# Latent decode loop: order of TensorE's and ScalarE's work within a step changed

### Which function is being tuned?

```python
c_all   = concatenate([gather_pages(cache_c, page_table), c])        # 256 latents a position
kpe_all = concatenate([gather_pages(cache_kpe, page_table), kpe])    # 32 rotary values
logits = (einsum('bthc,bsc->bhts', q_lat, c_all) + einsum('bthr,bsr->bhts', q_pe, kpe_all)) * MLA_SCALE
p = softmax(logits)
o = einsum('bhts,bsc->bthc', p, c_all)
```

### Which lines change?

On TensorE, step k's order becomes tiles 0, 1, 2, transposes of the probabilities of step k-1, tile 3, weighted sums of step k-1, logits of step k. On ScalarE it becomes copy of tile 0, exponent of step k-1, copy of tile 2, copy of the probabilities of step k-1, pxT of step k. The last step's exponent, transposes and sums follow the loop. VectorE's and GpSimd's programs stay as they are. The removed lines, which are the same operations in the old order, are in the listing above.

```diff
 # TensorE; cache_tile, turn_probabilities and sum_latents hold the old operations and waits
+                    for k in range(STEPS):
+                        half = k // G
+                        for j in range(3):
+                            cache_tile(k, j)
                         if k:
...
+                            turn_probabilities(k - 1)
+                        cache_tile(k, 3)
                         if k:
...
+                            sum_latents(k - 1)
+                        pe.wait_ge(cx_ca, 3 * k + 3)
+                        pe.wait_ge(cx_cd, 2 * k + 2)
...
+                        mm.then_inc(sx_ps, 1)
+                    turn_probabilities(STEPS - 1)
+                    sum_latents(STEPS - 1)
 # ScalarE; copy_tile, exponent and copy_probabilities likewise
+                    for k in range(STEPS):
+                        copy_tile(k, 0)
                         if k:
...
+                            exponent(k - 1)
+                        copy_tile(k, 2)
+                        if k:
+                            copy_probabilities(k - 1)
+                        act.wait_ge(cx_ps, 4 * k + 4)
+                        nc.scalar.activation(pxT[:, :, :].rearrange("p j n -> p (j n)"), PS[3][:, 0:512], ACT.Copy)\
+                            .then_inc(cx_ca, 1)
+                    exponent(STEPS - 1)
+                    copy_probabilities(STEPS - 1)
```

More of the change, by code:

```diff
@@ L2362, in _, with cache_tile @@
                     mm.then_inc(lat_pe, 1)
-                    for k in range(STEPS + 1):
-                        half = k // G
-                        if k < STEPS:
+                    def cache_tile(k, j):
+                        i = (4 * k + j) % NCX
+                        turn = (4 * k + j) // NCX + 1
+                        pe.wait_ge(cx_sem[i], cx_base[i] + 32 * turn)
+                        bank = j % 2
+                        if k == 0 and j == 1:
+                            pe.wait_ge(lat_dve, 3)
+                        if 4 * k + j >= 2:
+                            pe.wait_ge(cx_ca if bank == 0 else cx_cd, 2 * k + j // 2 + (k if bank == 0 else 0))
+                        for c in range(2):
+                            for s in range(4):
+                                nc.tensor.transpose(PS[bank][:, 512 * c + P * s:512 * c + P * s + P],
+                                                    cx[:, i, KV * s + P * c:KV * s + P * c + P], ident)
+                        mm = nc.tensor.transpose(PS[3][:, P * j:P * j + P], px[:, i], ident)
+                        mm.then_inc(cx_ps, 1)
@@ new lines, in turn_probabilities, with sum_latents @@
+                    def turn_probabilities(k):
+                        pe.wait_ge(sx_exp, k + 1)
+                        for s in range(4):
+                            mm = nc.tensor.transpose(PS[2][:, 512 + P * s:512 + P * s + P], prob[:, P * s:P * s + P], ident)
+                        mm.then_inc(sx_pt, 1)
+                    def sum_latents(k):
+                        pe.wait_ge(sx_ptc, k + 1)
+                        if k >= 1:
+                            pe.wait_ge(sx_o, k)
+                        for s in range(4):
@@ L2366, in _ @@
                             for j in range(4):
                                 i = (4 * k + j) % NCX
[L2368 to L2380, removed]
-                        if k:
[L2382 to L2399, removed]
@@ L2400, in _ @@
-                        if k:
[L2401 to L2410, removed]
+                                mm = nc.tensor.matmul(PS[3][32 * j:32 * j + 32, 512:512 + KV], probT[:, s, 32 * j:32 * j + 32],
+                                                      cx[:, i, KV * s:KV * s + KV], start=s == 0, stop=s == 3,
+                                                      tile_position=(0, 32 * j))
@@ new lines, in sum_latents @@
+                        mm.then_inc(sx_pv, 1)
+                    for k in range(STEPS):
+                        half = k // G
+                        for j in range(3):
+                            cache_tile(k, j)
+                        if k:
+                            turn_probabilities(k - 1)
+                        cache_tile(k, 3)
+                        if k:
+                            sum_latents(k - 1)
+                        pe.wait_ge(cx_ca, 3 * k + 3)
+                        pe.wait_ge(cx_cd, 2 * k + 2)
+                        for s in range(4):
+                            for j in range(4):
+                                nc.tensor.matmul(PS[2][32 * j:32 * j + 32, P * s:P * s + P], qp4[:, s, 4 * half + j, :],
+                                                 pxT[:, j], start=s == 0, stop=False, tile_position=(0, 32 * j),
+                                                 skip_group_check=True)
+                        for c in range(2):
+                            for j in range(4):
+                                mm = nc.tensor.matmul(PS[2][32 * j:32 * j + 32, 0:512], qlS[:, c, 4 * half + j, :], cxT[:, j, c],
+                                                      start=False, stop=c == 1, tile_position=(0, 32 * j),
+                                                      skip_group_check=True)
+                        mm.then_inc(sx_ps, 1)
@@ new lines, in copy_tile, with exponent @@
+                    def copy_tile(k, j):
+                        act.wait_ge(cx_ps, 4 * k + j + 1)
+                        nc.scalar.activation(cxT[:, j].rearrange("p c n -> p (c n)"), PS[0][:, :], ACT.Copy).then_inc(cx_ca, 1)
+                    def exponent(k):
+                        half, g = k // G, k % G
+                        act.wait_ge(sx_max, k + 1)
+                        nc.scalar.activation(corr[:, k:k + 1], top[:, half, g:g + 1], ACT.Exp, bias=ntop[:, k:k + 1])
+                        nc.scalar.activation(prob[:, :], PS[2][:, 0:512], ACT.Exp, bias=ntop[:, k:k + 1],
+                                             accum_out=part_sum[:, k:k + 1]).then_inc(sx_exp, 1)
@@ new lines, in copy_probabilities @@
+                    def copy_probabilities(k):
+                        act.wait_ge(sx_pt, k + 1)
+                        nc.scalar.activation(probT[:, :, :].rearrange("p s n -> p (s n)"), PS[2][:, 512:1024], ACT.Copy)\
+                            .then_inc(sx_ptc, 1)
+                    for k in range(STEPS):
+                        copy_tile(k, 0)
+                        if k:
+                            exponent(k - 1)
[5 more added lines that the diff above has]
+                            .then_inc(cx_ca, 1)
```

### What did one profiled run look like?

One profiled execution on the slowest core, in us unless ns is written; L12 is line 12 of the kernel. 1 busy time (PEld: TensorE's weight loads), 2 busy tenths in 40 slices (PEclk: granted clock), 3 DMA queues, 4 the chain that ended last, 5 costly groups with the idle time before them and its releaser, 6 DMA issues. The chain is left out here.

```text
span 2880.1 us, 37135 instructions
## 1 busy us (share of the span) xinstructions
PE 2104.6 (73%) x15513; PEld 1793.1 (62%) x15513; DVE 1037.9 (36%) x1748; ACT 685.8 (24%) x1186; POOL 286.9 (10%) x298
## 2 busy tenths in 40 slices
PE   4997688873133655314779999787648888799997
PEld 4996577761121323211779999674335557799997
DVE  3622634435085220464333333333312223333332
ACT  3423111111111222100232223232313322322332
POOL 0000000000000016104010011000034530100110
PEclk8998678875555655555889999897769999899999
DMA  5331000011500002003043333220034530433320
GB/s 145 86 89 53 0 1 1 1 15 21 86 26 0 0 22 88 15 1 118 1 131 89 87 87 89 76 67 12 1 99 133 173 124 1 125 88 94 88 74 30
DMA packets 242038, 175.38 MB, mean 61 GB/s; under 512 B 37180, under 2 KB 223313, under 8 KB 241780
## 3 DMA queue, kind: packets, MB, share of 16 engines
q1 hardware_dynamic: 224468, 117.94, 15.4%
q0 software_dynamic: 16896, 54.54, 6.1%
q10 hardware_dynamic: 544, 1.03, 0.1%
HBM read 163.92 MB, written 9.65 MB: 60 GB/s over the span
## 5 line engine op out<-in xcount | busy, mean ns | idle before, releaser
L298 PE MATMUL ps<-x_hi,w_hi 128*128 128x268 f32 x1424 | 299.2, 292 | 85.6 <-DVE w_lo L277 85.4
L298 PE MATMUL ps<-x_lo,w_hi 128*128 128x268 f32 x1424 | 295.7, 289 | 0.0
L298 PE MATMUL ps<-x_hi,w_lo 128*128 128x268 f32 x1424 | 295.0, 289 | 0.0
L277 DVE TENSOR_TENSOR w_lo<-raw,w_hi 128x1024 fp32r<-128x1024 f32 (+1 forms) x192 | 229.2, 1195 | 169.3 <-ACT w_hi L272 169.3
L272 ACT ACTIVATE w_hi<-raw 128x1024 fp32r<-128x1024 f32 (+1 forms) x192 | 197.4, 1030 | 362.4 <-PE ps L298 349.2
L298 PEld LDWEIGHTS ps<-x_hi,w_hi 128*128 128x128 f32 x1424 | 226.5, 192 | 88.2 <-issue 68.3
L298 PEld LDWEIGHTS ps<-x_lo,w_hi 128*128 128x128 f32 x1424 | 227.1, 192 | 0.0
L298 PEld LDWEIGHTS ps<-x_hi,w_lo 128*128 128x128 f32 x1424 | 225.8, 191 | 0.0
L298 PE MATMUL ps<-hid_hi,w_hi 128*128 128x268 f32 x1024 | 210.8, 287 | 0.0
L298 PE MATMUL ps<-hid_lo,w_hi 128*128 128x268 f32 x1024 | 209.6, 286 | 0.0
L298 PE MATMUL ps<-hid_hi,w_lo 128*128 128x268 f32 x1024 | 209.4, 286 | 0.0
(11 more groups left out here) (518 smaller groups left out, 3493.3 us busy)
## 6 DMA issues: line engine op xcount, KB each, us to landing
raw<-in_w_up SPq DMA_DIRECT2D x64, 512.0 KB, 4.0
raw<-in_w_down SPq DMA_DIRECT2D x64, 512.0 KB, 3.9
raw<-in_w_in_ab SPq DMA_DIRECT2D x32, 512.0 KB, 3.8
raw<-in_w_out_ab SPq DMA_DIRECT2D x8, 512.0 KB, 3.9
raw<-in_w_out_c SPq DMA_DIRECT2D x8, 512.0 KB, 4.4
bias_rows<-brow SPq DMA_DIRECT2D x1, 3136.0 KB
band<-bias_rows SPq DMA_DIRECT2D x8, 320.0 KB, 4.9
raw<-in_w_in_c SPq DMA_DIRECT2D x5, 512.0 KB, 3.8
```

Source lines behind the costliest of these rows:

```text
L277: nc.vector.tensor_tensor(w_lo[:, n % NSPLIT, :nk], raw[:, n % NRAW, :nk], w_hi[:, n % NSPLIT, :nk].bitcast(F32), ALU.subtract).then_inc(s ...
L298: mm = nc.tensor.matmul(PS[n % 2][:, 512 * s:512 * s + HALF], w, x[:, k, s * HALF:(s + 1) * HALF], start=a, stop=b)
```

### How long did it take before?

| what | value |
|---|---|
| time, median of 3 runs (lowest to highest) | 2884.05 us (2877.34 to 2889.38) |
| the profiled execution's own time | 2883.02 us |
| its span | 2880.1 us |
| TensorE busy, share of the span | 2104.6 us, 73% |
| the latent decode loop, first transpose to last probabilities | 2129.3 to 2366 us |
| granted TensorE clock, 2173 to 2368 us | 1.00 in each stretch of 13 us |
| from the first to the last exponent (L2446), 15 steps | 2165.1 to 2364.8 us |
| mean of L2445, of L2446's exponent, of its read of the sum | 295, 668 and 191 ns |
| GpSimd busy, 2251 to 2264 us | 6.67 us of 13 |

### Did it help?

Slower: a run takes 1.6% more time than it did.

| what | before | after |
|---|---|---|
| time, median of 8 runs | 2884.71 us (2877.34 to 2889.38) | 2930.19 us (2920.27 to 2934.52) |
| ratio to before, 95% interval | | 1.0156 [1.0139, 1.0173] |
| the profiled execution's own time and span | 2883.02 and 2880.1 us | 2938.66 and 2936.9 us |
| first to last step's maximum (15 steps) | 2163.8 to 2363.5: 199.7 us | 2174.4 to 2416.5: 242.1 us |
| mean step | 13.3 us | 16.1 us |

The kernel became slower by 45.5 us. In the two profiled executions the loop's 15 steps grew by 42.4 us (242.1 less 199.7). Their spans lie 56.8 us apart, but 8.8 us of that arose before the loop, in work that is the same in both: the first gather starts at 2131.44 instead of 2122.62.

A forecast was written before the change was run, and what follows sets the result against it. TensorE was taken to set the loop's pace. 14 steps at 0.97 less 0.4 us save 8.0 us, the last logits come some 1.2 us later: net about 7 of 2884 us, so 2877 us, range 2868 to 2888.

The forecast's parts named there:

- The 0.97 us wait ahead of the logits is filled: TensorE's wait for VectorE's copy of tile 3: the last step's sums fill it, saving up to 0.97 us a step.
- Half of it (0.4 us) is given back because the transposes need the whole array: Next tile's transpose, now following the 32-column logits, must wait for the whole array: 0.4 us a step charged.
- The exponent behind tile 0's copy is just in time: ScalarE's exponent is done at about 2262.1, TensorE's tile 2 at about 2262.2, so no new wait was expected.
- the rival story of the late exponent: Exponent late each step, TensorE idles before the probabilities' transposes: about 6 us lost, 2890 us; slower by over 0.5%: 0.04.
- A step is filled with TensorE's own work at full clock: Latent decode loop: TensorE sets the pace, its own work filling nearly all of the 13.3 us mean step.
- GpSimd has slack, and gets its buffers back earlier: GpSimd, which issues the loop's gathers, has time to spare and gets buffers released earlier; no cost was charged.

### Why was the prediction wrong?

The forecast was 2877 us, some 7 us saved; the kernel took 2930.19 us, 45.5 us more than before.

The main cause: TensorE's work ends later while indirect gathers issued by GpSimd are in flight, and the change moved the gathers to another part of the step, where that costs more. Without gathers in the loop a step takes 10.70 us in the old order and 9.64 us in the new; with them 13.8 and 17.1 on average. So the gathers cost a step 3.1 us before the change and some 7.5 us after it. Moving only the gathers in the old order, by one wait on GpSimd, took that kernel to 2927.92 us, 1.0131 [1.0114, 1.0148] of before, close to the change's own 1.0156 [1.0139, 1.0173].

Point by point:

- *The 0.97 us wait ahead of the logits is filled.* Right: 14.6 us in 15 steps fell to 1.4 us. It brought nothing, because a larger wait arose elsewhere.
- *Half of it (0.4 us) is given back because the transposes need the whole array.* Wrong in size: without gathers the reordering saves 1.06 us a step, all of the wait and a little more. Nothing was given back.
- *The exponent behind tile 0's copy is just in time.* Right where nothing else disturbs: without gathers the new order keeps its 9.64 us. With ScalarE's old order put back and TensorE's new one kept, the kernel still took 2936.43 us, so the rival story of the late exponent, the forecast's strongest way to be slower, is out too. That the forecast gave slower by over 0.5% a chance of 0.04 rested on this story, the only one that it priced.
- *A step is filled with TensorE's own work at full clock.* This is the step that failed first. The logits looked like 6 us of work; 2.85 us is what they take alone. In the old order that was the whole cost of the gathers (5.7 to 6.5 us, 5.9 on average, less 2.85 makes the 3.1 us a step). It hid in the profile as busy time and as "issue" waits of TensorE's weight loads. The trace read ahead held the hint: the mean step was 13.3 us, but the last, which has no gather beside it, took 10.72. And at the start of the loop, beside 24 gathers in a row, ScalarE's copy of tile 0 came 13.05 us after the row of its transposes.
- *GpSimd has slack, and gets its buffers back earlier.* This is the step that turned a gain into a loss. The release comes with the end of the weighted sums. With the sums ahead of the logits the gathers start at 2250.66, 0.5 us after the logits' first matmul, instead of at 2259.04, when the first of the next step's transposes had begun. An earlier release was counted as harmless; it changed which work the 10 us of gathers run beside.

Where the time of one step went (17.56 us with gathers, 9.64 without): the logits 6.1 us instead of 2.8 (3.3 more), tiles 0 and 1 5.85 us after the maximum instead of 2.15 (3.7 more), together 7.0 of the 7.9 us. Most of the rest fits the clock: TensorE's rows end at 2255.06, it was granted 0.50 from 2260 us at the latest, and when its work resumed at 2261.75 the third tile's transposes took 1.94 us instead of 1.06. So the clock's drop is an effect of the late completions and a small part of the loss. This is argued from the trace; no run held the clock up with the gathers in place.

Could the gathers just be released later? Started after the logits in the new order, they left tile 0 alone (1.13 us after the maximum, against 4.28), but then tile 3 and the next logits, with the sums between them, were slow (9.03 us from the logits' first matmul to their end, against 2.84), and the kernel took 2924.74 us. So of the starts that were tried none was free, which is no surprise with gathers of some 10 us in a step of 10. The old order had the cheapest by luck: its gathers began beside the transposes of tiles 0 to 3, which kept their pace (their copies start 2.86, 3.91, 5.24 and 6.50 us after the maximum, and 2.84, 3.89, 5.22 and 6.47 without gathers). Why these did, while tiles 0 and 1 beside gathers that had started earlier did not, is open. No run gave the new order the old one's overlap, so how much of the loss goes back to the earlier start alone isn't shown either.

It is also open what it is about the gathers. The same bytes in plain copies issued by SyncE, at 238 GB/s over whole steps, left a step at 9.63 us, so traffic into SBUF as such is ruled out. Not separated are GpSimd's making of the descriptors, the indirect form, the software queue that carries them, and the pages of the table instead of consecutive ones; neither an indirect gather from another engine nor a plain copy from GpSimd was tried. Late loading of code is no likely rival: from 2170 to 2360 us the packets of the larger instruction queue took about 1.1 us each in the changed kernel (11 packets, 0.4% of 16 engines' time) and as much with the plain copies (16, 0.6%). Nor is it shown that the work itself is slow: the signal of its end may come late instead. In the changed kernel the granted clock fell between 2258 and 2260 us, when by its consumer tile 0 was still unfinished, which fits an array that had nothing to do; but that is no proof.

The Trainium skill ("SBUF — State Buffer", section "SBUF: two separate sides") states that the engines' ports and the DMA side are disjoint, so that a DMA can't be slowed by a compute instruction or the other way round. The plain copies agree with it. With the gathers TensorE was late all the same: 13.8 against 10.70 us a step in one and the same order. Whether a port has to do with it no run shows; that work beside a DMA can't be slowed does not hold here, and the measurement decides.

### What carries over to other kernels?

Whoever changes when a buffer is released changes when the transfers behind it run; ask what they will run beside, even where the transfers themselves have time to spare. Find a step of the same loop without transfers (here the last) and compare its length: 10.7 against 13.6 us said that a fifth of each step was not TensorE's own work. And judge TensorE's progress by when its consumers start, not by its own rows, where the releaser is given as "remote" or as something absurd.

### What did the runs show of the hardware that was not expected?

- Beside gathers that GpSimd issued, TensorE's logits took 5.7 to 6.5 us in the old order and up to 6.2 in the new, instead of 2.85, and in the new order tile 0's copy could start only 2.9 to 4.3 us after the logits' end, instead of 1.1. VectorE's and ScalarE's copies kept their lengths (1.23 and 1.02 us).
- Where the hold-up shows in TensorE's rows, the small groups of matmuls come some 0.7 or 1.4 us apart (2220.61, 2222.06, 2222.78 and 2223.51 in the new order with later gathers). No run tells what sets that pace.
- TensorE's rows can be several microseconds ahead of its results: 16 matmuls shown as over at 2252.95 released VectorE at 2256.30. At the start of the loop, beside 24 gathers in a row, tile 0's transposes started by their row at 2127.78 and released ScalarE at 2140.83; with plain copies the same took 2.22 us.
- Plain copies of consecutive pages, 512 and 64 KB each and issued by SyncE, brought 238 GB/s beside TensorE at full clock without slowing a step (9.63 to 9.65 us, against 9.64 with no transfers).
